# Mixture-of-experts router fed from the unnormalised residual, with a shorter path to the first gather

**Trace summary.** How to read it: one execution, slowest core, us unless ns; L and a number is a source line. 1 busy time by engine, 2 the same in 40 slices (tenths; PEclk the granted TensorE clock), 3 DMA queues, 4 the chain that set the end, 5 groups by cost and what they waited for, 6 DMA issues and landing times.

```text
span 1506.7 us, 28763 instructions
## 1 busy us (share of the span) xinstructions
PE 1419.7 (94%) x12594; PEld 792.7 (53%) x12594; DVE 445.7 (30%) x849; ACT 187.0 (12%) x410; POOL 159.7 (11%) x232
## 2 busy tenths in 40 slices
PE   7878889999999998879899999999999999999998
PEld 6757764444444875765445345453453544535444
DVE  6998764000001388683210100200102001010010
ACT  2222221000001041321010000000000000000000
POOL 3432245000000215220000000000000000000000
PEclk9989999999999999999799999999999999999999
DMA  7311012544443331002399999999999999999996
GB/s 269 121 47 57 29 43 98 179 148 146 152 154 140 114 113 57 29 28 84 115 350 387 353 385 337 364 383 347 383 349 344 392 351 367 354 357 397 344 363 243
DMA packets 95730, 349.18 MB, mean 232 GB/s; under 512 B 10864, under 2 KB 10864, under 8 KB 95600
## 3 DMA queue, kind: packets, MB, share of 16 engines
q1 hardware_dynamic: 95600, 347.29, 62.2%
HBM read 346.20 MB, written 1.05 MB: 230 GB/s over the span
## 4 chain that ended last, share of the span: by engine, by line
PE 79%; DVE 17%; issue 2%; POOL 1%; ACT 1%; DMA 1%; DVEq 0%; SPq 0%; ACTq 0%; POOLq 0%
PE ps L1159 30%; PE ps L1197 15%; PE ps L1042 9%; PE ps L1065 5%; PE ps L737 3%; PE ps L1130 2%; PE ps L996 2%; PE ps L1118 2%; DVE arena L2010 1%; PE ps L1174 1%; DVE arena L1992 1%; PE ps L1026 1%; DVE arena L1993 1%; DVE arena L1889 1%; PE ps L884 1%
## 5 line engine op out<-in xcount | busy, mean ns | idle before, releaser
L1159 PE MATMUL ps<-ring,arena 128*32 128x512 f32 (+1 forms) x4608 | 463.7, 557 | 1.0 <-DVE arena L2226 0.7
L1159 PEld LDWEIGHTS ps<-ring,arena 128*32 128x32 f32 x4608 | 149.4, 110 | 299.2 <-issue 293.3
L1197 PE MATMUL ps<-ring,arena 128*32 128x256 f32 x4224 | 232.5, 379 | 0.0
L1197 PEld LDWEIGHTS ps<-ring,arena 128*32 128x32 f32 x4224 | 136.6, 110 | 91.8 <-issue 4.8
L2213 DVE TENSOR_TENSOR arena<-arena,ps 128x256 f32<-128x256 f32 (+1 forms) x72 | 27.8, 398 | 525.6 <-ACT arena L1537 525.6
L1042 PE MATMUL ps<-ring,arena 128*128 128x512 f32 x320 | 140.8, 593 | 2.8 <-DVE arena L2049 2.8
L737 PE MATMUL ps<-arena,ring 128*128 128x256 f32 x512 | 115.3, 385 | 0.0
L737 PEld LDWEIGHTS ps<-arena,ring 128*128 128x128 f32 x512 | 98.0, 193 | 17.5 <-issue 3.1
L1042 PEld LDWEIGHTS ps<-ring,arena 128*128 128x128 f32 x320 | 59.9, 190 | 75.2 <-issue 75.2
L1065 PE MATMUL ps<-ring,arena 128*128 128x512 f32 x176 | 77.2, 592 | 0.0
L2049 DVE TENSOR_TENSOR arena<-arena,ps 128x256 f32<-128x256 f32 x22 | 8.3, 417 | 202.1 <-ACT arena L1519 202.1
(11 more groups left out here) (368 smaller groups left out, 1242.2 us busy)
## 6 DMA issues: line engine op xcount, KB each, us to landing
ring<-in_gu_moe SPq DMA_DIRECT2D x352, 512.0 KB, 6.7
ring<-in_d_moe SPq DMA_DIRECT2D x176, 512.0 KB, 7.2
ring<-in_mix_w SPq DMA_DIRECT2D x60, 516.0 KB, 4.4
ring<-in_gu_dense SPq DMA_DIRECT2D x44, 512.0 KB, 3.5
ring<-in_d_dense SPq DMA_DIRECT2D x22, 512.0 KB, 3.5
sw<-in_small_w SPq DMA_DIRECT2D x2, 928.0 KB, 10.1
x<-in_x SPq DMA_DIRECT2D x2, 512.0 KB, 4.7
out_x<-x SPq DMA_DIRECT2D x4, 256.0 KB, 3.2
```

What stands on the lines that cost most here:

```text
L1159: ins = mm(o, xgT[:, k, cols(g)], m, start=(k == 0), stop=(k == KT - 1))
L1197: ins = mm(ps[cols(j), 4 + g, 0:256], stationary(q, u, g), w[:, 256 * j:256 * j + 256], start=(u == 0), stop=(u == D_UNITS - 1))
```

**Starting point.**

| what | before |
|---|---|
| median of 3 runs | 1505.9 us |
| profiled execution, its own time | 1508.38 us |
| span of the trace | 1506.7 us |
| TensorE matmuls busy | 1419.7 us (94%) |
| VectorE, ScalarE, GpSimd busy | 445.7, 187.0, 159.7 us |
| HBM read | 346.20 MB, 230 GB/s over the span |
| granted TensorE clock, 700 to 709 us | 1.00 |
| granted TensorE clock, 714 to 727 us | 0.50 |
| granted TensorE clock, 727 to 735 us | 0.55 |
| granted TensorE clock, 735 to 780 us | 1.00 |
| share of the DMA engines, 709 to 714 us and 714 to 727 us | 0.63 and 0.00 |
| share of the DMA engines, 735 to 780 us | 0.83 |

**Reference program.**

```python
x = x + mixed @ w_out[layer]
h = rms_norm(x, ln_ffn[layer])          # x * rsqrt(mean(x*x) + 1e-6) * gain

# moe_swiglu(h, ...), N_EXPERTS = 8, TOP_K = 2, D_FF = 2816
logits = tokens @ router_w + router_b
top_logit, top_idx = lax.top_k(logits, TOP_K)
gates = jax.nn.softmax(top_logit, axis=-1)
...
# for each expert e and the tokens that chose it
y = (silu(xb @ w_gate[e]) * (xb @ w_up[e])) @ w_down[e]
...
x = x + sum over the two choices of gate * y
```

**Patch.** The four residual quarters are transposed as they are, without norm and gain. The gain is multiplied into the router's weights once, by GpSimd, and the norm factor is applied to the logits as they are read from PSUM. ScalarE now makes the factors alone (sum of squares, bias with epsilon) and writes `xh`. The ranking takes the difference of the logits once and needs three VectorE steps for what were four, and the bias is added in the same step as the factor. The gate weights, the gate pattern `Gg` and the total counts move behind what the first gather needs. The first gather writes banks 4 and 5, the total counts bank 7, and the first expert (`alone`) has no scatter and no addition of it.

```diff
             def router():
                 w = v3(ww("router"), KT)
-                for tt in range(TT):
-                    if tt:
-                        norm_transpose(1, "h2", 2, 1)
-                    need(pe, h_evac, 1, 6 + 2 * tt)
-                    for k in range(KT):
-                        ins = mm(ps[:, 6, tt * NE:(tt + 1) * NE], hT[:, k, tt * P:(tt + 1) * P], w[:, k, :],
+                for q in range(4):
+                    need(pe, x_mixed, 1, q + 1)
+                    at = 512 * (q % 2)
+                    transposes(1, ("h2", q), [x[:, q // 2, at + i * P:at + (i + 1) * P] for i in range(4)])
+                pe.wait_ge(router_w.sem, 1)
+                for q in range(4):
+                    tt = q // 2
+                    xT_done(pe, q)
+                    for k in range(4 * (q % 2), 4 * (q % 2) + 4):
+                        ins = mm(ps[:, LOGITS[tt], 0:NE], hT[:, k, tt * P:(tt + 1) * P], w[:, k, :],
                                  start=(k == 0), stop=(k == KT - 1))
-                ins.then_inc(router_s.sem, 1)
+                    if q % 2:
+                        ins.then_inc(router_s.sem, 1)
 
                 pe.wait_ge(router_d.sem, 1)
...
-                mm(ps[:, 1, 8:16], m_lt[:], sel[:, 8:16], start=False, stop=True)
-                mm(ps[:, 5, 0:8], ones[:], sel[:, 0:8], start=True, stop=False)
-                mm(ps[:, 5, 0:8], ones[:], sel[:, 8:16], start=False, stop=True).then_inc(router_s.sem, 1)
+                mm(ps[:, 1, 8:16], m_lt[:], sel[:, 8:16], start=False, stop=True).then_inc(router_s.sem, 1)
+
+            def totals():
+                sel = rt[:, 0:16]
+                mm(ps[:, 7, 0:8], ones[:], sel[:, 0:8], start=True, stop=False)
+                mm(ps[:, 7, 0:8], ones[:], sel[:, 8:16], start=False, stop=True).then_inc(router_s.sem, 1)
...
-                def expert(e, last):
-                    v, ve = e - 1, e - 1 + ps_no
-                    pe.wait_ge(xg_ready.sem, 2 * v + 2)
-                    gate_up(v, 0, range(GUQ))
-                    scatter(ve)
+                def expert(e, last, alone=False):
+                    v, ve = e - 1, e - 2 + ps_no
+                    if alone:
+                        pe.wait_ge(xg_ready.sem, 1)
+                        gate_up(v, 0, (0, 1))
+                        pe.wait_ge(xg_ready.sem, 2)
+                        gate_up(v, 0, (2, 3))
+                    else:
+                        pe.wait_ge(xg_ready.sem, 2 * v + 2)
+                        gate_up(v, 0, range(GUQ))
+                        scatter(ve)
...
-                gather(first - 1 + ps_no)
                 if ps_no == 0:
+                    pe.wait_ge(xn_ready.sem, 2)
+                    gather(0, 4)
+                    totals()
                     for e in range(first, first + NE - 1):
-                        expert(e, False)
+                        expert(e, False, e == first)
...
+                def router_norm():
+
+                    for q in range(4):
+                        tt, cols_ = q // 2, slice(512 * (q % 2), 512 * (q % 2) + 512)
+                        need(act, x_mixed, layer, q + 1)
+                        do(A(xh[:, tt, cols_], x[:, tt, cols_], ACT.Square, accum_out=ssh[:, q:q + 1]))
+                        if q % 2 == 0:
+                            do(A(ssx[:, tt:tt + 1], ssh[:, q:q + 1], ACT.Identity, scale=1.0 / D, bias=eps_r[:]))
+                        else:
+                            do(A(rsx[:, tt:tt + 1], ssh[:, q:q + 1], ACT.Ln, scale=1.0 / D, bias=ssx[:, tt:tt + 1]))
+                            do(A(rsx[:, tt:tt + 1], rsx[:, tt:tt + 1], ACT.Exp, scale=-0.5), rs_out)
+                        if q == 1:
+                            t = has(act, layer, ("h2", 0))
+                            do(act.copy(hT[:, 0:4, 0:P], v3(t, 4)), xT_act)
+                    for tt in range(TT):
+                        do(A(xh[:, tt, :], x[:, tt, :], ACT.Identity, scale=rsx[:, tt:tt + 1]), xn_ready)
...
+            w = v3(ww("router"), KT)
+            do(pool.tensor_tensor(w, w, bc(pp(1, "ln_ffn"), [P, KT, NE], 2), ALU.mult), router_w)
...
-                norm(layer, 2, add_mixed)
+                for q in range(4):
+                    add_mixed(q)
+                for q in range(1, 4):
+                    t = has(dve, layer, ("h2", q))
+                    k = 4 * (q % 2)
+                    do(dve.tensor_copy(hT[:, k:k + 4, (q // 2) * P:(q // 2 + 1) * P], v3(t, 4)), xT_dve)
...
-            dve.wait_ge(router_s.sem, 1)
-            do(tt_op(lg3, v3(ps[:, 6, 0:16], 2), bc(pp(1, "router_b"), [P, 2, NE], 1), ALU.add))
-            do(tt_op(q4, lj, le, ALU.is_equal))
-            do(tt_op(q4, q4, bc(tie[:], [P, 2, NE, NE], 1), ALU.mult))
-            do(tt_op(g4, lj, le, ALU.is_gt))
-            do(tt_op(g4, g4, q4, ALU.add))
+            for a in range(2):
+                need(dve, rs_out, 1, 2 + a + 1)
+                dve.wait_ge(router_s.sem, a + 1)
+                do(stt(lg3[:, a, :], ps[:, LOGITS[a], 0:NE], rsx[:, a:a + 1], pp(1, "router_b"), ALU.mult, ALU.add))
+            do(tt_op(d4, lj, le, ALU.subtract))
+            do(stt(q4, d4, 0.0, bc(tie[:], [P, 2, NE, NE], 1), ALU.is_equal, ALU.mult))
+            do(stt(g4, d4, 0.0, q4, ALU.is_gt, ALU.add))
...
             def experts(first, ps_no):
-                choose(0, g_ready)
-                dve.memset(GT, 0.0).then_inc(gt_ready.sem, 1)
-                dve.memset(ys, 0.0).then_inc(ys_ready.sem, 1)
+                choose(0)
                 if ps_no == 0:
-                    count_overflow()
+                    gate_table()
+                gates(0)
```

More of the change, by code:

```diff
@@ L281, in trunk @@
         rgate, rsel, rpos = (v3(rtab[:, 18 * i:18 * i + 18], 2) for i in range(3))
+        eps_r = sb("eps_r", [P, 1])
         st_at = [0]
@@ L422, in trunk @@
         ys_ready = flag("ys_ready", 1)
-        router_s = flag("router_s", 2)
+        router_s = flag("router_s", 4)
         router_d = flag("router_d", 2)
@@ L426, in trunk @@
         router_m = flag("router_m", 1)
+        router_w = flag("router_w", 1)
+        xT_act = flag("xT_act", 1)
+        xT_dve = flag("xT_dve", 3)
+        xn_ready = flag("xn_ready", 2)
         def need(eng, f, layer, i):
@@ L604, in scatter_place, with xT_done @@
             return (4 * tt + j, 0) if last else (4 + j, 256 * tt)
+        LOGITS = [place["wo", q][0] for q in range(2)]
+        def xT_done(eng, q):
+            if q == 0:
+                eng.wait_ge(xT_act.sem, 1)
+            else:
+                eng.wait_ge(xT_dve.sem, q)
         DENSE_GU, DENSE_Y = (7, 1), (0, 3, 4, 5)
@@ L706, in _ @@
                 experts(1 + 2 * NE, 2)
-                sp.wait_ge(x_added.sem, 3 * (4 * NE + 4))
+                sp.wait_ge(x_added.sem, 3 * (4 * NE + 4) - 4)
             for i in range(4):
                 tt, at = i // 2, 512 * (i % 2)
-                sp.wait_ge(x_added.sem, 4 * NE + i + 1)
+                sp.wait_ge(x_added.sem, 4 * (NE - 1) + i + 1)
                 sp.dma_start(out[tt * P:(tt + 1) * P, at:at + 512], x[:, tt, at:at + 512]).then_inc(out_sem, 16)
@@ L1121, in scatter, with gather @@
                                 ins.then_inc(sc_full.sem, 1)
-            def gather(v):
+            def gather(v, bank=0):
                 pe.wait_ge(g_ready.sem, v + 1)
@@ L1129, in gather @@
                         for tt in range(TT):
-                            ins = mm(ps[:, r, i * CAP:(i + 1) * CAP], xh[:, tt, k * P:(k + 1) * P], G[:, tt, :],
+                            ins = mm(ps[:, bank + r, i * CAP:(i + 1) * CAP], xh[:, tt, k * P:(k + 1) * P], G[:, tt, :],
                                      start=(tt == 0), stop=(tt == TT - 1))
@@ L1202, in experts @@
             def experts(first, ps_no):
-                def expert(e, last):
-                    v, ve = e - 1, e - 1 + ps_no
-                    pe.wait_ge(xg_ready.sem, 2 * v + 2)
-                    gate_up(v, 0, range(GUQ))
-                    scatter(ve)
+                def expert(e, last, alone=False):
[9 more added lines that the diff above has]
+                        scatter(ve)
                     gate_up(v, 1, (0, 1))
-                    pe.wait_ge(x_added.sem, 4 * ve + 4)
+                    if not alone:
+                        pe.wait_ge(x_added.sem, 4 * ve + 4)
                     for tt in range(TT):
@@ L1229, in expert @@
                     if not last:
-                        gather(ve + 1)
+                        gather(e + ps_no)
                     down(v, 1, quad_rows(1)[4:])
@@ L1233, in expert @@
                     down(v, 2, quad_rows(2))
-                gather(first - 1 + ps_no)
                 if ps_no == 0:
+                    pe.wait_ge(xn_ready.sem, 2)
+                    gather(0, 4)
+                    totals()
                     for e in range(first, first + NE - 1):
-                        expert(e, False)
+                        expert(e, False, e == first)
                 else:
```

(71 more changed lines are left out.)

**Outcome.** New time over old: 0.9941, so faster.

The change makes the kernel faster. In the first comparison the median went from 1506.33 to 1497.78 us (4 runs each), ratio 0.9941 with a 95% interval of 0.9926 to 0.9956. A second comparison with more runs (6 against 14) gave 1495.52 against 1508.62 us, ratio 0.9922, interval 0.9908 to 0.9936, which is 11.8 us of 1508.62 (9.7 to 13.9); the two medians lie 13.1 us apart, inside that interval. The profiled execution took 1498.14 us (1508.38 before).

The account below looks back on a forecast made before the run. Bound: short dependent steps up to the first expert, then TensorE alone. Savings of 6, 2.2 and 2.8 us make 11.0; plus 1.3 for clock, less 0.4 for weights: 11.9 us, 1494.0 us, range 1490.5 to 1498.0.

Parts of the forecast that it names:

- the shorter chain from the output projection to the logits: Projection end to last logits: residual add 1.2 us, transposes 1.0, sixteen logit products 3.9; last logits at 714.7, 6 us earlier.
- From the logits to the gather: Last logits to first gather: 6.57 us lose two VectorE steps, two total-count matmuls, one gate-pattern step, about 2.2 us.
- The clock during the gather: Gather ahead of first expert: TensorE rests less, clock may stay up for part; 0 to 3.3 us, taken as 1.3.
- The scatter of zeros: First expert: dropping the scatter takes its 2.80 us off the chain.
- The reserve of 0.4 us for weights: First expert, transfers at a share of 1.01: part of the 2.8 us may return as weight waits; 0.4 taken off.
- The rival in the forecast: Saturated transfers set the pace and ScalarE's normalised rows come late: 1505.5 us, no change; within 0.2% given 0.04.
- the handover behind the gather: Between gather and first expert: the totals there cost what the wait for the second copy cost before, no gain.

**Why the prediction was right, and which of its terms were off.**

**The main cause of the gain is the shorter chain from the output projection to the logits.** With no norm between the residual and the transposes, the last logits came 5.2 to 5.6 us after the end of the projection instead of 12.1, where the second set of logits had run at 1.2 GHz (3.58 us; the first set, at 2.4 GHz, took 1.95). With the norm alone put back in front of the transposes, one tile after the other as before, that stretch took 12.1 us again and the kernel was 6.4 us slower than the changed one (1501.89 against 1495.52 us). The forecast had 6 us for this; it measured 6.5 to 6.9 in two traces of the changed kernel, more than half of the 11.6 and 11.8 us that they gained in all. The term was a little small. It put the last residual addition (1.2 us), the last transposes (1.0) and the logits (3.9) in a row, 6.1 us. On the chip the last addition ran under the transposes of the first three quarters, and all the transposes and all the logits took 1.75 + 3.49 = 5.24 us without a gap.

**From the logits to the gather** the forecast took off 2.2 us for two VectorE steps of the ranking, two matmuls for the totals and one gate pattern. The traces gave 6.57 to 4.39 us, 2.2. The sum was right and its parts were not, which is luck: the ranking lost one VectorE step and not two (0.3 us up to the first counting matmul), and both gate patterns left the path, not one. These two patterns, from the chain of the kernel before, took 1.17 us and the totals 0.87:

```profile
725.84 0.58 DVE arena L2195
...
726.66 0.59 DVE arena L2195
```

With the gate work and the totals put back ahead of the gather the stretch took 6.40 us, and the first expert started 1.2 to 1.3 us later. Of the 2.0 us, 0.37 are the totals, which then no longer stood behind the gather; the rest differs with the moment at which the clock fell and rose in each trace. The medians, 1497.22 against 1495.52 us, are too close to say more.

**The clock during the gather** was the first term that failed. The forecast gave 1.3 us for "TensorE now rests less, so the clock may stay up". It does rest less: in the kernel after, TensorE had no pause from 700 to 714 us. But the granted clock fell at about 715.1 us (a mean of 0.59 over 714 to 720 is 4.9 us at 0.5) and rose at about 725.3 (0.62 over 720 to 727 is 5.3 us at 0.5). In a second trace of the same kernel the mean was 0.81 over 713 to 714 and 0.52 over 720 to 724, so it fell at 713.6, in the middle of the logits, with TensorE at work (1.00 us busy of 1.00), and rose at 723.8:

```profile
713.00:714.00 1.00, 1.00 (x9) 1.00 (x9) 0.00 (x0) 0.97 (x2) 0.00 (x0) 0.81 0.25 90
720.00:724.00 4.00, 4.00 (x21) 4.00 (x21) 1.40 (x3) 0.00 (x0) 0.00 (x0) 0.52 0.00 0
```

The gather took 6.67 and 6.10 us instead of 7.06: 0.4 and 1.0 us. What did change is the length of the low stretch: 10.2 us in all six traces at the full clock without the norm in front of the transposes, against 17.1 with the norm put back and 20.5 in the kernel before (713.7 to 734.2, from means of 0.83 over 713 to 714 and 0.55 over 727 to 735). The 128-column transposes put between the 8-column logit matmuls did not keep the clock up: it fell at 714.3 and the first expert started 0.7 to 0.8 us later than without them. In all eight traces at the full clock it fell 4.6 to 6.5 us after the end of the projection, whether TensorE had paused since (as in the kernel before) or not. So a pause ahead of it is not needed for this fall; what brings it, and what would prevent it, stays open.

**The scatter of zeros** was the second: forecast 2.8 us less 0.4 for waits on the weights, measured 1.8 to 2.0 (first expert 95.67 to 93.82 and 93.70 us; with the scatter put back 95.55). It was read as 2.80 us of TensorE work on the chain, without asking what ran under it. ScalarE loads the SiLU table there, 1.28 us, when the first third of the round's sums is complete; then come the SiLU and the product, and the next round waits for that product. The timeline of the kernel before shows the load under the last gate/up matmuls and the SiLU and product in the shadow of the scatter (755.75):

```profile
754.35 1.28 ACT L1537 ACT_TABLE_LOAD   x1 [30.79 <-PE ps L1159]
...
755.64 0.94 ACT L1537 ACTIVATE arena<-ps 128x256 f32<-128x256 f32 x3
...
755.75 2.87 PE L1118 MATMUL ps<-arena 32*128 32x256 f32 x48
756.06 1.08 DVE L2213 TENSOR_TENSOR arena<-arena,ps 128x256 f32<-128x256 f32 x3 [21.11 <-ACT arena L1537]
```

and the timeline of the kernel after shows TensorE held up by them. The weight load that starts at 747.88 waited 1.69 us for the product and the matmuls 0.78 us; 2.80 less 0.78 is 2.0 us, the most that the scatter could give back:

```profile
745.62 1.28 ACT L1591 ACT_TABLE_LOAD   x1 [28.13 <-PE ps L1183]
...
746.92 0.94 ACT L1591 ACTIVATE arena<-ps 128x256 f32<-128x256 f32 x3
...
747.40 1.08 DVE L2284 TENSOR_TENSOR arena<-arena,ps 128x256 f32<-128x256 f32 x3 [20.58 <-ACT arena L1591]
747.88 0.27 PEld L1183 LDWEIGHTS ps<-ring,arena 128*32 128x32 f32 x8 [1.69 <-DVE arena L2284]
747.88 2.47 PE L1183 MATMUL ps<-ring,arena 128*32 128x512 f32 x20 [0.78 <-DVE arena L2284]
```

The Trainium skill, page "ScalarE: Activation LUTs", section "What ACT_TABLE_LOAD costs", gives about 1283 ns for the load, and 1.28 us is what the trace has. The same page of the Trainium skill adds a drain of about 1380 ns for a total of about 2.66 us; here the first SiLU starts 746.92 - 745.62 = 1.30 us after the start of the load, so for this switch the shorter time stands.

Moving that load into the gather's time did not bring back the 0.8 us: the first expert then took 93.92 us, and the weight loads waited 1.20 us for a weight unit in its place and 0.64 us for another. So two limits seem to lie nearly on top of each other there, the SiLU chain and the stream of weights: the transfers ran at a share of 1.00 (736.3 to 741.3 us, kernel after). This rests on one trace, and such waits come and go: in the two traces of the changed kernel the first expert shows none, nor does it with the gate work or the scatter put back; with the norm in front (1.6 us), with transposes between the logits (1.2) and with the table early (1.8) it does. The reserve of 0.4 us for weights was the right idea, though no wait for weights shows in the first expert of the changed kernel itself.

**The rival in the forecast**, that the transfers would set the pace and leave no change at all, did not come true: from the second expert on the time is the same within 1.4 us (666.77 against 666.81 and 665.44), and everything saved ahead of it reaches the end. The rows that ScalarE normalises were not late either: they were written by 715.5 us, and the gather, which began at 719.30, waited for its 0/1 matrix.

**The total.** Forecast 11.9 us and 1494.0 us. The changed stretches gave 11.6 and 11.8 us, the timed comparisons 8.6 (interval 6.6 to 11.1) and 11.8. That the sum came out so closely is partly luck, beyond that of the miscounted steps ahead of the gather: 0.5 to 0.9 us too little in front of the logits, and 0.3 in the handover behind the gather (0.66 us before, 0.37 after, forecast as equal), cancel 0.3 to 0.9 us too much for the clock and 0.4 to 0.6 too much for the scatter. The first timed difference may be the smaller one because of the unchanged stages ahead, which ended 1.04 us later in one trace than in the other and within 4.7 us over all traces at the full clock; the two intervals (the second is 9.7 to 13.9 us) overlap, and no trace settles it.

**What to carry to other kernels.**

Price a removed piece of work by what runs in its shadow, not by its own length: 2.80 us of scatter was worth 1.8 to 2.0, because it had covered the end of a chain of table load, activation and product; with the load moved away too, the weight stream stood next in line in the one trace taken. Where a chain of small steps sits in front of a long steady phase, the handovers count more than the busy time: applying the norm factor to the 8 logits of a token instead of its 1024 columns took 6.4 us off. When the unchanged part of a kernel scatters by more than the gain, compare the changed stretches from a common event, here the end of the projection.

**What the runs showed of the hardware that was not expected.**

- The clock of TensorE fell to 1.2 GHz in four of six traces while it was working without a pause, up to 1.9 us before the end of the logit matmuls with 8 columns each; in the other two it fell 0.2 and 1.2 us after them (the second is the one with the gate work put back). The low stretch lasted 10.2 us in all six; it was 17.1 us with the norm put back in front and 20.5 us in the kernel before, with their pauses.
- Where a low stretch keeps its length, work that starts later in it runs more of its time at the full clock: the same gather took 6.67, 6.20, 6.10 and 5.65 us with 6.1, 5.1, 4.9 and 3.9 us of it at 1.2 GHz, and 3.74 us at the full clock.
- One execution, that of the kernel with the early table load, ran at a granted clock of 0.85 throughout and took 1671.09 us, where the same kernel otherwise took 1492.79 to 1498.86. Nothing in these runs says why.
